# Second work item of the expert stage: bias products behind its third chunk, clamp waits bank by bank, one low part on GpSimd

### What is the reference?

```python
def expert_block(args):            # xb: tokens of one expert, e: the expert
    xb, e = args
    gu = xb @ w_gate_up[e] + b_gate_up[e]
    gate = jnp.minimum(gu[:, :D_FF], SWIGLU_LIMIT)
    up = jnp.clip(gu[:, D_FF:], -SWIGLU_LIMIT, SWIGLU_LIMIT)
    hid = (up + 1.0) * gate * jax.nn.sigmoid(SWIGLU_ALPHA * gate)
    return hid @ w_down[e] + b_down[e]
```

### Which lines change?

In item 1's gate and up part, TensorE no longer opens the banks with the bias pairs. It waits for the high part of the tokens, and its first product of each bank starts that bank; the wait for the gate clamp stands ahead of banks 0 and 1, that for the up clamp ahead of banks 2 and 3, that for the low part of the tokens ahead of the products that read it. The bias pairs are accumulated behind the third chunk and the transposes of item 0's hidden rows. The low part of item 1's second chunk (number 13) is made by GpSimd instead of VectorE; VectorE only counts it on, once the low token part is there. The low part of its third chunk (14) is made behind the two products for `hid` instead of ahead of them.

```diff
+        s_early_lo = sem("s_weights_lo_of_chunk_13")
@@ gpsimd
                     nc.gpsimd.dma_start(w_d.rearrange("(t p k) c -> p t (k c)", p=P, k=TOPK),
                                         weight[:].rearrange("p (t k) -> p t k", t=TT)).then_inc(s_wout, 16)
+                    pool.wait_ge(e_h, chunk_number(-1, 13) + 1)
+                    nc.gpsimd.tensor_tensor(mlo[split_slot(13)][:], mraw[:, raw_slot(13), :],
+                                            mhi[split_slot(13)][:].bitcast(F32), ALU.subtract).then_inc(s_early_lo, 1)
                     pool.wait_ge(s_tx, 1)
                     gather(2)
@@ vector
                     clamp(0, first=True)
                     tokens_lo(1)
-                    weights_lo(dve, -1, 13)
-                    weights_lo(dve, -1, 14)
+                    dve.wait_ge(s_gl, 1)
+                    dve.wait_ge(s_early_lo, 1)
+                    dve.sem_inc(e_l, 1)
                     gated(0)
                     dve.wait_ge(s_prod, 1)
                     dve.wait_ge(s_sig, 1)
                     nc.vector.tensor_tensor(hid, up, sig, ALU.mult).then_inc(s_hid, 1)
+                    weights_lo(dve, -1, 14)
@@ tensor
-                    def gate_up(i, m0, first=False, turn_within=False):
-                        pe.wait_ge(s_exp2, i + 1)
-                        if not first:
-                            pe.wait_ge(s_gate, i)
-                            pe.wait_ge(s_up, i)
+                    def bias_pairs(start):
                         for m in range(2):
                             for part in range(2):
                                 rows = slice(HALF * part, HALF * part + HALF)
                                 pe.matmul(gate_up_bank[:, 2 * part + m, :], expert[rows, :], bias[rows, m * GW:(m + 1) * GW],
-                                          start=True, stop=False)
-                        if not first:
+                                          start=start, stop=False)
+
+                    def gate_up(i, m0, first=False, turn_within=False):
+                        pe.wait_ge(s_exp2, i + 1)
+                        if turn_within:
+                            pe.wait_ge(s_gh, i)
+                        elif first:
+                            bias_pairs(True)
+                        else:
+                            pe.wait_ge(s_gate, i)
+                            pe.wait_ge(s_up, i)
+                            bias_pairs(True)
                             pe.wait_ge(s_gl, i)
@@
                                 for n in range(4):
-                                    pe.matmul(gate_up_bank[:, n, :], xgT_hi[:, k, :], w_hi[:, n, :], start=False, stop=False)
+                                    begins = turn_within and k == 0
+                                    if begins and n % 2 == 0:
+                                        pe.wait_ge((s_gate, s_up)[n // 2], i)
+                                    pe.matmul(gate_up_bank[:, n, :], xgT_hi[:, k, :], w_hi[:, n, :], start=begins, stop=False)
                                     pe.matmul(gate_up_bank[:, n, :], xgT_hi[:, k, :], w_lo[:, n, :], start=False, stop=False)
+                                if turn_within and k == 0:
+                                    pe.wait_ge(s_gl, i)
@@
                             if turn_within and k == TURN_HIDDEN_AFTER:
                                 turn_hidden(i - 1)
+                                bias_pairs(False)
```

### Where does the old version spend its time?

How to read it: one execution, slowest core, us unless ns; L and a number is a source line. 1 busy time by engine, 2 the same in 40 slices (tenths; PEclk the granted TensorE clock), 3 DMA queues, 4 the chain that set the end, 5 groups by cost and what they waited for, 6 DMA issues and landing times.

```text
span 1808.6 us, 23932 instructions
## 1 busy us (share of the span) xinstructions
PE 1784.1 (99%) x8584; PEld 1479.2 (82%) x8584; DVE 1448.5 (80%) x1075; ACT 1104.0 (61%) x901; POOL 705.8 (39%) x393
## 2 busy tenths in 40 slices
PE   8999999999999999999999999999999999999997
PEld 6888888898888887888888888888888888888885
DVE  4336667774334689999999999999999999999997
ACT  4223563343332357777777777777777777777774
POOL 1000102430100015645654664466456546645653
PEclk9999999999999999999999999999999999999999
DMA  5223524014442659999999999999999999999996
GB/s 185 97 93 99 174 77 140 18 31 163 151 132 90 238 192 344 381 381 392 371 374 384 380 380 371 385 377 374 378 381 375 372 391 372 381 376 387 370 368 217
DMA packets 127010, 503.94 MB, mean 279 GB/s; under 512 B 25224, under 2 KB 25432, under 8 KB 93940
## 3 DMA queue, kind: packets, MB, share of 16 engines
q1 hardware_dynamic: 114496, 478.57, 69.0%
q0 software_dynamic: 10128, 24.40, 5.8%
q10 hardware_dynamic: 2340, 0.33, 0.1%
HBM read 485.66 MB, written 26.26 MB: 283 GB/s over the span
## 4 chain that ended last, share of the span: by engine, by line
PE 92%; DVE 4%; ACT 1%; issue 1%; DMA 1%; POOL 0%; DVEq 0%; POOLq 0%; ACTq 0%; SPq 0%
PE PB L2440 13%; PE PB L2441 12%; PE PB L2445 12%; PE PB L2343 11%; PE PB L2457 6%; PE PB L2460 6%; PE PB L2458 6%; PE PB L1999 4%; PE PB L2001 4%; PE PB L2000 4%; PE PB L2136 3%; PE PB L2408 1%; PE PB L2402 1%; DVE mlo L524 1%; PE PB L2306 1%
## 5 line engine op out<-in xcount | busy, mean ns | idle before, releaser
L524 DVE TENSOR_TENSOR mlo<-mraw,mhi 128x2048 fp32r<-128x2048 f32 x384 | 903.7, 2394 | 49.4 <-ACT mhi L520 49.3
L520 ACT ACTIVATE mhi<-mraw 128x2048 fp32r<-128x2048 f32 x384 | 725.5, 1915 | 152.4 <-PE PB L2445 144.0
L2440 PE MATMUL PB<-mhi,xgT_hi 128*128 128x512 f32 x1012 | 398.0, 393 | 0.6 <-DVE mlo L524 0.3
L2441 PE MATMUL PB<-mlo,xgT_hi 128*128 128x512 f32 x1012 | 394.5, 390 | 0.0
L2445 PE MATMUL PB<-mhi,xgT_lo 128*128 128x512 f32 x1012 | 270.9, 389 | 0.0
L900 POOL TENSOR_TENSOR glu<-glu 128x1024 f32<-128x1024 f32 x31 | 76.5, 2467 | 436.7 <-DVE glu L1871 436.7
L2440 PEld LDWEIGHTS PB<-mhi,xgT_hi 128*128 128x128 f32 x1012 | 189.9, 188 | 51.7 <-issue 10.2
L2445 PEld LDWEIGHTS PB<-mhi,xgT_lo 128*128 128x128 f32 x1012 | 189.9, 188 | 40.0
L2441 PEld LDWEIGHTS PB<-mlo,xgT_hi 128*128 128x128 f32 x1012 | 190.0, 188 | 38.8
L2457 PE MATMUL PB<-mhi,hT_hi 128*128 128x512 f32 x496 | 195.8, 395 | 0.0
L2458 PE MATMUL PB<-mlo,hT_hi 128*128 128x512 f32 x496 | 193.1, 389 | 0.0
(11 more groups left out here) (377 smaller groups left out, 2751.1 us busy)
## 6 DMA issues: line engine op xcount, KB each, us to landing
mraw<-in_w_gate_up_dram SPq DMA_DIRECT2D x256, 1024.0 KB, 9.6
mraw<-in_w_down_dram SPq DMA_DIRECT2D x128, 1024.0 KB, 7.8
raw<-in_w_in_dram SPq DMA_DIRECT2D x27, 1024.0 KB, 5.1
qkvT<-in_w_in_dram SPq DMA_DIRECT2D x7, 1024.0 KB, 5.0
qkvT<-in_w_o_gdn_dram SPq DMA_DIRECT2D x4, 1024.0 KB, 4.9
qkvT<-in_w_o_sconv_dram SPq DMA_DIRECT2D x4, 1024.0 KB, 5.0
qkvT<-in_w_mix_out_dram SPq DMA_DIRECT2D x4, 1024.0 KB, 5.0
qkvT<-in_x_dram SPq DMA_DIRECT2D x4, 512.0 KB, 5.3
```

The costliest lines, as they stand in the source:

```text
L520: nc.scalar.activation(mhi[split_slot(m)][:], mraw[:, raw_slot(m), :], ACT.Copy).then_inc(e_h, 1)
L524: nc.vector.tensor_tensor(mlo[split_slot(m)][:], mraw[:, raw_slot(m), :], mhi[split_slot(m)][:].bitcast(F32), ALU.subtract).then_inc(e_l, 1)
L2440: pe.matmul(gate_up_bank[:, n, :], xgT_hi[:, k, :], w_hi[:, n, :], start=False, stop=False)
L2441: pe.matmul(gate_up_bank[:, n, :], xgT_hi[:, k, :], w_lo[:, n, :], start=False, stop=False)
```

### How long did it take before?

| | |
|---|---|
| Time, median of 3 | 1811.14 us (1810.69 to 1811.60) |
| Profiled execution: time, span | 1810.8 us, 1808.6 us |
| PE busy | 1784.1 us (99%) |
| DVE busy | 1448.5 us (80%) |
| ACT busy | 1104.0 us (61%) |
| POOL busy | 705.8 us (39%) |
| Stretch 680 to 692 us: PE, DVE, ACT, POOL busy | 9.87, 11.78, 10.56, 4.72 us |
| Stretch 692 to 706 us: PE, DVE, ACT, POOL busy | 14.00, 14.00, 10.52, 10.47 us |

### What was predicted before the run?

TensorE was taken to bound the kernel before and after: 0.95 us gained at the third chunk, less 0.9 us for bias pairs, plus a later 0.3 us wait, made 0.35 to 0.4 us faster, 1810.8 us, range 1809.8 to 1811.9.

### What happened to the run time?

The kernel needs nearly the same time, 0.22% more.

The changed kernel takes 1814.72 us (median of 20 runs, 1813.63 to 1815.73) against 1810.75 us (1809.52 to 1811.95) of the kernel before in as many: ratio 1.0022, 95% interval 1.0016 to 1.0028. It is slower by some 4 us.

A forecast was written before the change was run, and what follows sets the result against it.

The forecast's parts named there:

- ahead of need: Before item 1: GpSimd's 128 x 2048 subtraction takes 4.57 us, started near 676.2 and done at 681, before its result is needed.
- The rival in the prediction: VectorE's traffic doubles GpSimd's subtraction to 9.1 us; third low part ends near 690.1, time 1813.6 us; chance of slower 0.03.
- what was said of it: Item 1: first product near 681.05, 1.8 us sooner; third chunk gains 0.95 us, bias pairs then cost 0.9 us.
- Their term of 0.9 us: Behind item 1's third chunk: bias pairs, hidden before, cost four products of some 0.23 us, 0.9 us.
- The gain of 0.95 us at the third chunk: Item 1's third chunk starts near 687.5 instead of 688.47, held by its low part, which VectorE ends at 687.48.
- The wait of 0.3 us ahead of item 2: TensorE's later wait for a low part, 0.3 us, should go because VectorE is one subtraction (2.29 us) ahead.
- the sum: Whole kernel: about 0.05 us left at item 1 plus the later 0.3 us wait, 0.35 to 0.4 us faster, about 0.02%.

### Why was the prediction wrong?

The forecast was 0.35 us faster, 1810.8 us; measured were 1814.72 against 1810.75 us, 4.0 us slower (ratio 1.0022, interval 1.0016 to 1.0028), outside the range of 1809.8 to 1811.9 us.

**The main cause.** GpSimd's subtraction of chunk 13 (both inputs in SBUF) runs from 676.02 to 681.45 us and holds up VectorE's subtraction of chunk 12 (item 1's first), which starts at 676.96 and takes 6.64 us instead of 2.28. The two clamps come 4.2 us late, TensorE's first product of item 1 can't start before 684.88 us, and it has then been idle for 5.13 us. With GpSimd's subtraction put alone into the kernel before, the time rose to 1815.45 us (ratio 1.0028, interval 1.0016 to 1.0039); with TensorE's part of the change alone, and both low parts made by VectorE in their old place, it was 1809.66 us (0.9994, interval 0.9985 to 1.0003).

**The step that failed** is the one that said that GpSimd, started near 676.2, is done near 681 "ahead of need". Its own length was nearly right (5.43 us against 4.57). Missed was what it does to the engine beside it. The rival in the prediction had the contention the wrong way round: it stretched GpSimd's instruction, not VectorE's, and put the loss behind the clamps instead of ahead of them. That its time, 1813.6 us, came within 1.1 us of the measured one is luck. The profile of the kernel before had a hint of the contention. On the page of its profile, GpSimd's additions of one element per row (L888) took 1.99 us in the mean, most of them in the loop beside VectorE's subtractions, and only 0.19 us at 680.26, when VectorE was at its clamps:

```profile
L888 POOL TENSOR_TENSOR idle<-idle 128x1 f32<-128x1 f32 x64 | 127.1, 1985 | 9.8 <-DMA token_sums_scratch<-y_rows,now 3.1
680.26 0.19 POOL L888 TENSOR_TENSOR idle<-idle 128x1 f32<-128x1 f32 x1
719.80 2.13 POOL L888 TENSOR_TENSOR idle<-idle 128x1 f32<-128x1 f32 x1
```

There GpSimd's instructions were the ones held up. The prediction did not ask whether VectorE's could be held up in turn.

The Trainium skill says this outright, SBUF — State Buffer, section "Who interferes with whom": a VectorE instruction with two SBUF inputs contends with a GpSimd instruction that reads SBUF, and by the "Issue order" point there the one that comes first blocks the other. The trace agrees: GpSimd came first by 0.94 us, and 2.15 of VectorE's 6.64 us lie behind GpSimd's end at 681.45. It agrees with the roles exchanged too: GpSimd's subtraction began 1.0 us before VectorE's preceding one ended and took 5.43 us instead of 4.57. The same section of the Trainium skill says that a VectorE instruction with at most one SBUF input, outside the two-port modes, does not contend. That agrees as well: with GpSimd's subtraction moved to 680.92 us, the up clamp and the low token part, both of which read PSUM, kept their 1.21 us beside it, VectorE's subtraction was back at 2.28 us, and the time was 1812.62 us (ratio 1.0010, interval 1.0001 to 1.0019).

**The clock.** The prediction counted all products at full clock. After 5.13 us of idle time the granted clock was 0.50 (1.2 GHz) for the whole first chunk, which took 5.25 us; in the kernel before the idle time there was 1.90 us and the clock stayed at 1.00. With 20 products of no use filling the wait, the clock stayed at 1.00 and the chunk took 3.21 us, but the next chunk but one then waited 0.94 us for VectorE. So the slow clock cost 0.9 us at the fourth chunk (18.71 us behind the token transposes, 17.77 with the wait filled), of 5.46 us in all; the bias pairs cost 0.7, and the late VectorE the rest, about 3.8. The slow clock widens the loss and doesn't make it.

**What held.** In the main, TensorE's part does what was said of it: run alone, its first product came at 2.19 instead of 3.98 us behind the token transposes, and by the fourth chunk the gain was gone (13.42 against 13.25 us), through a wait of 1.00 us for a low part and through the bias pairs, which were free before and no longer are. Their term of 0.9 us was too large: the stretch from the third to the fourth chunk grew from 3.66 to 4.35 us, by 0.7. The gain of 0.95 us at the third chunk was counted with the second chunk's low part there in time; with VectorE making it, 0.5 us was measured, and no run has it from another engine in time, so 0.95 is not shown. The wait of 0.3 us ahead of item 2 is gone, as forecast. It is gone in every run in which VectorE makes one subtraction less; in those TensorE also comes 2.1 to 5.0 us later, so which of the two removed it is not shown.

**What the sum lacked.** Every loop item takes 35.30 us instead of 35.34 us. Over 29 items that is about 1.1 us, and it brings the delay from 5.0 us at item 2 to 3.9 us at the end, close to the measured difference of 4.0. The difference lies in each item's first gate and up chunk, 2.85 us instead of 2.89. The shorter pitch appeared in each of the four kernels with TensorE's part and in neither of the two without it, so it belongs to that part, though the loop's own products are the same. With TensorE's part alone 0.9 us of it was lost again at the end of the loop, where the weights came too late. What in that part shortens the pitch was not tried and stays open.

### What carries over to other kernels?

Before work is given to GpSimd, look at what VectorE does in the same stretch: where both read two tensors from SBUF, in these traces the second to start waited out the first, and a subtraction that GpSimd does in 4.6 to 5.4 us pushed VectorE's critical clamps back by 4.2 us to save it 2.3. Put such work beside VectorE's operations on PSUM, and only if its result may come that late: here that placement took away the hold-up, and the kernel was still 1.8 us slower than before. And products that run inside a wait are free: moving them out to start the first real product sooner pays only if the inputs of the next chunks are there sooner too.

### What was not expected of the hardware?

- A GpSimd subtraction of 128 x 2048 stretched VectorE's from 2.28 to 6.64 us, but left 128 x 1024 operations that read an input from PSUM at 1.21 us.
- GpSimd's own subtraction took 5.43 us where it began 1.0 us before the end of one of VectorE's, and 4.61 us beside operations on PSUM.
- One idle stretch of 5.13 us on TensorE was followed by 5.2 us at a granted clock of 0.50; one of 1.90 us was not.
- The pitch of a loop whose own TensorE products were unchanged went from 35.34 to 35.30 us with a change to the TensorE code ahead of it.
